# Three of four down products as seven block products with sums of blocks

### Which function is being tuned?

```python
for i in range(DEPTH_2):
    ...
    h = layer_norm(ALPHA * h + y, ln_g[i, 0], ln_b[i, 0])
    u = jnp.square(jax.nn.relu(h @ w_up[i])) @ w_down[i]
    h = layer_norm(ALPHA * h + u, ln_g[i, 1], ln_b[i, 1])
    h = h + jax.nn.sigmoid(h @ w_ple_gate[i]) * (p[i] @ w_ple[i])
```

### Which lines change?

In three of the four quarters the down product (512 tokens x 1024 hidden by 1024 hidden x 1024 features) is cut into 2 x 2 blocks on all sides and made of seven block products in place of eight, in Winograd's form of Strassen's scheme. One block product is 24 matmuls of 512 columns and reads one 128x2048 weight operand. VectorE makes the sums of the activation blocks (`pair_second`) and adds each product to one or two blocks of the result (`take`). GpSimd makes three sums of weight blocks (`w_sum`), VectorE the fourth (`last_w_sum`), and ScalarE and VectorE split all four. A third slot of split weights is added, the kept copies of X become the buffers of the weight sums, and the loop over the quarters is written out.

```diff
+SEVEN_QS = 3
+        A11, S3, S2, S4, S1, A12, A22 = range(7)
+        B11, T1, T2, B22, T3, B21, T4 = range(7)
+        PRODUCTS = ((A11, (4, 5)), (S1, (6, 7)), (S2, (2, 3)), (S4, (6, 7)), (S3, (0, 1)), (A12, (4, 5)), (A22, (0, 1)))
+        NEEDS = {A11: 1, S1: 2, S2: 3, S4: 3, S3: 4, A12: 2, A22: 2}
...
+                W_SUM = [X[:, 0:2, :].rearrange("p a b -> p (a b)"), X[:, 2:4, :].rearrange("p a b -> p (a b)")]
+                SLOTS = [(wh[cu % 2], wl[cu % 2]), (wh[1 - cu % 2], wl[1 - cu % 2]), tuple(wide)]
...
     GpSimd
+                        def split_for(q, n, k):
+                            i = 11 * q + n
+                            if i > 2:
+                                pool.wait_ge(w_used.h, used0 + i - 2)
+                            landed(k)
...
+                        def w_sum(q, n, a, b):
+                            for quarter in pieces(4):
+                                x = pool.tensor_tensor(W_SUM[n % 2][:, quarter], a[:, quarter], b[:, quarter], ALU.subtract)
+                            x.then_inc(rest["w_sums"].h, 1)
+                            pool.wait_ge(*at("w_sums", 3 * q + n + 1))
+                        def seven(q):
+                            k = cu + 8 * q
+                            even, odd = raw[k % RAW], raw[1 - k % RAW]
+                            for j in (2, 3):
+                                split_for(q, j, k + j).then_inc(w_split.h, 1)
+                            x = split_for(q, 4 + B11, k + 4)
+                            landed(k + 5)
...
+                            w_sum(q, 0, odd, even)
+                            pool.sem_inc(w_split.h, 1)
+                            landed(k + 6)
+                            w_sum(q, 1, even, W_SUM[0])
+                            pool.wait_ge(*at("w_dve", 5 * q + 1))
+                            w_sum(q, 2, even, odd)
+                            pool.sem_inc(w_high.h, 1)
+                            pool.sem_inc(w_split.h, 1)
+                            split_for(q, 4 + B22, k + 6).then_inc(w_split.h, 1)
+                            split_for(q, 4 + B21, k + 7).then_inc(w_split.h, 1)
+                            for j in range(2):
+                                split_for(q + 1, j, k + 8 + j).then_inc(w_split.h, 1)
...
     TensorE
+                        def product(q, n):
+                            a, banks = PRODUCTS[n]
+                            (h, x) = SLOTS[(11 * q + 4 + n) % 3]
+                            if n in (B11, B22, B21):
+                                arrived(pe, 8 * q + cu + 4 + (0, 0, 0, 2, 0, 3)[n])
+                            else:
+                                pe.wait_ge(*at("w_dve", 5 * q + {T1: 1, T2: 2, T3: 3, T4: 5}[n]))
+                            for j in range(2):
+                                b = PS[banks[j]][:, :]
...
+                                for k in range(4):
+                                    if j == 0 and n < 5:
+                                        pe.wait_ge(*at("up_low", 16 * q + 4 * k + NEEDS[a]))
+                                    tok = slice(P * j, P * j + P)
+                                    ah, al = (y[:, 0, tok] for y in operands(a, 1, k))
+                                    c = slice(512 * k, 512 * k + 512)
+                                    r = three(b, ((ah, al), (h[:, c], x[:, c])), k == 0, k == 3)
...
     ScalarE
+                        def w_high_part(q, n):
+                            k = {T1: 0, T2: 1, T3: 2, T4: 3}[n]
+                            i = 11 * q + 4 + n
...
+                            act.wait_ge(w_used.h, used0 + i - 2)
+                            nc.scalar.activation(SLOTS[i % 3][0][:, :], W_SUM[k % 2], ACT.Copy).then_inc(rest["w_act"].h, 1)
...
+                        for q in range(SEVEN_QS):
+                            for i in range(3):
+                                pair(q, i)
+                            w_high_part(q, T1)
+                            pair(q, 3)
+                            for n in (T2, T3, T4):
+                                w_high_part(q, n)
...
     VectorE
+                            summed(1, v.tensor_tensor(SA[:, 1:3, :], halves(R[1][:, :]), halves(o[:, :]), ALU.mult))
+                            summed(2, v.tensor_tensor(s1, a22, e[:, second], ALU.add))
+                            summed(3, v.tensor_tensor(o[:, first], s1, e[:, first], ALU.subtract))
+                            summed(4, v.tensor_tensor(o[:, second], a12, o[:, first], ALU.subtract))
+                            summed(5, v.tensor_tensor(e[:, second], a22, o[:, first], ALU.subtract))
+                            low_part(q, i, 2, operands(S1, 3, i), SA[:, :, :])
+                            low_part(q, i, 3, operands(S2, 2, i), halves(o[:, :]))
+                            low_part(q, i, 4, operands(S3, 1, i), e[:, second].unsqueeze(1))
...
+                        def w_low_part(q, n):
+                            k = {T1: 0, T2: 1, T3: 2, T4: 3}[n]
+                            h, x = SLOTS[(11 * q + 4 + n) % 3]
+                            dve.wait_ge(*at("w_act", 4 * q + k + 2))
+                            v.tensor_tensor(x[:, :], W_SUM[k % 2], h[:, :].bitcast(F32), ALU.subtract).then_inc(rest["w_dve"].h, 1)
+                        def last_w_sum(q):
+                            k = cu + 8 * q + 7
+                            dve.wait_ge(raw_in[k % RAW].h, 16 * ((k - k % RAW) // RAW + 1))
+                            v.tensor_tensor(W_SUM[1], raw[k % RAW][:, :], W_SUM[1], ALU.subtract).then_inc(rest["w_dve"].h, 1)
...
+                        for q in range(SEVEN_QS):
+                            if q:
+                                take(q - 1, 6)
+                            for i in range(3):
+                                pair_first(q, i)
+                                pair_second(q, i)
+                            w_low_part(q, T1)
+                            pair_first(q, 3)
+                            pair_second(q, 3)
+                            w_low_part(q, T2)
...
+                            take(q, 0)
+                            take(q, 1)
+                            w_low_part(q, T3)
+                            last_w_sum(q)
+                            take(q, 2)
+                            take(q, 3)
+                            w_low_part(q, T4)
+                            take(q, 4)
+                            take(q, 5)
```

More of the change, by code:

```diff
@@ L92, in layer_rest_chunks @@
     for q in range(4):
-        parts += [f_chunks(up[:, 1024 * q:1024 * (q + 1)]), t_chunks(down[1024 * q:1024 * (q + 1)])]
+        d = down[1024 * q:1024 * (q + 1)]
+        parts += [f_chunks(up[:, 1024 * q:1024 * (q + 1)]), block_chunks(d) if q < SEVEN_QS else t_chunks(d)]
     g = t_chunks(gate)
@@ L362, in f_tile @@
         def f_tile(psum, slot, m, xh=XTh, xl=XTl):
+            h, x = (wh[slot], wl[slot]) if isinstance(slot, int) else slot
             for k in range(KT):
                 c = slice(256 * k + P * m, 256 * k + P * m + P)
-                last = three(psum, ((wh[slot][:, c], wl[slot][:, c]), (xh[:, k, :], xl[:, k, :])), k == 0, k == KT - 1)
+                last = three(psum, ((h[:, c], x[:, c]), (xh[:, k, :], xl[:, k, :])), k == 0, k == KT - 1)
             return last
@@ L504, in begin @@
                 g_b.base += TT
+                for s in (turned, high, low):
+                    s.base += 2 * TT
         def toeplitz(eng, dst, table, off, w, sig):
@@ L874, in build @@
         rest = {k: signal("rest_" + k) for k in (
-            "stats", "rstd", "rows", "turned", "high", "low", "relu", "square", "up_high", "up_low",
+            "stats", "rstd", "rows", "relu", "square", "up_high", "up_low", "sums", "w_sums", "w_act", "w_dve",
             "down_taken", "gate", "ple_kept", "x_new", "x_turned", "x_high", "x_low", "p_in", "p_high", "p_low", "vectors")}
+        rest.update(turned=turned_rows, high=rows_high, low=rows_low)
         DOWN_QS = 4
+        A11, S3, S2, S4, S1, A12, A22 = range(7)
+        B11, T1, T2, B22, T3, B21, T4 = range(7)
+        PRODUCTS = ((A11, (4, 5)), (S1, (6, 7)), (S2, (2, 3)), (S4, (6, 7)), (S3, (0, 1)), (A12, (4, 5)), (A22, (0, 1)))
+        NEEDS = {A11: 1, S1: 2, S2: 3, S4: 3, S3: 4, A12: 2, A22: 2}
         def layer_rest(layer, vecs, turn):
@@ L900, in up_bank @@
                 def up_bank(q, u):
-                    return PS[2 + u if isinstance(q, int) and q == 0 and u in (2, 3) else u % 4]
+                    return PS[(0, 1, 4, 5)[u] if q == 0 and u < 4 else (2, 3, 0, 1)[u % 4]]
                 def blocks(x):
@@ L944, in _ @@
                     def _(sp):
-                        sp.dma_start(pT[:, :, :], t["p_2"][layer].rearrange("(k p) s -> p k s", p=P)).then_inc(rest["p_in"].h, 16)
-                        sp_stream(sp, 41)
+                        for k in range(c0 + AHEAD + RAW, cu + 8 * SEVEN_QS + 2):
+                            if k > cu + 2 and (k - cu) % 8 == 1:
```

(143 more changed lines are left out.)

137 lines of the change are left out of this document (82 added, 55 removed).

### What does the profiler show before the change?

One profiled execution on the slowest core, in us unless ns is written; L12 is line 12 of the kernel. 1 busy time (PEld: TensorE's weight loads), 2 busy tenths in 40 slices (PEclk: granted clock), 3 DMA queues, 4 the chain that ended last, 5 costly groups with the idle time before them and its releaser, 6 DMA issues. The chain is left out here.

```text
span 3863.4 us, 50909 instructions
## 1 busy us (share of the span) xinstructions
PE 3597.6 (93%) x19658; PEld 2933.2 (76%) x19658; DVE 1525.5 (39%) x2601; ACT 909.0 (24%) x2424; POOL 2086.0 (54%) x1809
## 2 busy tenths in 40 slices
PE   8999997899998999999858999988999999889999
PEld 6787883687776888878756888776888878678887
DVE  5522316887255311243374221336311334531113
ACT  2333333223135110011151111134100123511101
POOL 5555540634642566656654666642666654256665
PEclk9999995988998999999978999998999999899999
DMA  3236880243221222222202222221222222122222
GB/s 134 95 111 103 100 122 32 104 116 103 105 80 52 104 98 96 90 89 87 87 2 82 88 98 98 87 88 70 78 99 98 93 94 88 55 96 95 98 98 77
DMA packets 96733, 346.76 MB, mean 90 GB/s; under 512 B 27414, under 2 KB 46230, under 8 KB 61720
## 3 DMA queue, kind: packets, MB, share of 16 engines
q1 hardware_dynamic: 84176, 318.31, 27.5%
q10 hardware_dynamic: 12360, 25.70, 1.9%
HBM read 320.90 MB, written 18.87 MB: 88 GB/s over the span
## 5 line engine op out<-in xcount | busy, mean ns | idle before, releaser
L319 POOL TENSOR_TENSOR wl<-raw,wh 128x512 fp32r<-128x512 f32 x1076 | 1388.9, 1322 | 21.8
L315 POOL CAST wh<-raw 128x1024 fp32r<-128x1024 f32 x538 | 558.2, 1067 | 1418.1 <-PE bank L360 1106.1
L358 PE MATMUL bank<-XTh,wh 128*128 128x512 f32 (+1 forms) x2448 | 951.0, 388 | 39.7 <-DVE XTl L1207 15.1
L359 PE MATMUL bank<-XTh,wl 128*128 128x512 f32 (+1 forms) x2448 | 936.4, 383 | 0.0
L360 PE MATMUL bank<-XTl,wh 128*128 128x512 f32 (+1 forms) x2448 | 936.0, 382 | 0.0
L358 PEld LDWEIGHTS bank<-XTh,wh 128*128 128x128 f32 x2448 | 468.8, 191 | 149.1 <-issue 26.5
L360 PEld LDWEIGHTS bank<-XTl,wh 128*128 128x128 f32 x2448 | 468.0, 191 | 89.5
L359 PEld LDWEIGHTS bank<-XTh,wl 128*128 128x128 f32 x2448 | 468.6, 191 | 84.0
L359 PE MATMUL bank<-wh,HTl 128*128 128x512 f32 x1024 | 403.4, 394 | 0.0
L358 PE MATMUL bank<-wh,HTh 128*128 128x512 f32 x1024 | 401.7, 392 | 0.0
L360 PE MATMUL bank<-wl,HTh 128*128 128x512 f32 x1024 | 397.5, 388 | 0.0
(11 more groups left out here) (374 smaller groups left out, 4012.5 us busy)
## 6 DMA issues: line engine op xcount, KB each, us to landing
raw<-in_weights SPq DMA_DIRECT2D x270, 1024.0 KB, 4.8
B<-bias_d ACTq DMA_DIRECT2D x8, 1024.0 KB, 5.6
B<-bias_a ACTq DMA_DIRECT2D x8, 512.0 KB, 13.2
bias_d<-O SPq DMA_DIRECT2D x16, 256.0 KB, 21.0
MO<-HS SPq DMA_DIRECT2D x64, 64.0 KB, 2.7
bc<-in_ln_g ACTq DMA_DIRECT2D x8, 512.0 KB, 6.4
bc<-in_ln_b ACTq DMA_DIRECT2D x8, 512.0 KB, 7.6
X<-in_x SPq DMA_DIRECT2D x4, 512.0 KB, 8.1
```

The costliest lines, as they stand in the source:

```text
L315: x = pool.tensor_copy(wh[s][:, half], raw[r][:, half])
L319: x = pool.tensor_tensor(wl[s][:, quarter], raw[r][:, quarter], wh[s][:, quarter].bitcast(F32), ALU.subtract)
L358: nc.tensor.matmul(psum, sh, mh, start=first, stop=False)
L359: nc.tensor.matmul(psum, sl, mh, start=False, stop=False)
```

### What were the times without the change?

| | before |
|---|---|
| time, median of 3 | 3860.22 us |
| the profiled execution: time | 3865.52 us |
| the profiled execution: span | 3863.4 us |
| TensorE (PE) busy | 3597.6 us, 93% |
| GpSimd (POOL) busy | 2086.0 us, 54% |
| VectorE (DVE) busy | 1525.5 us, 39% |
| ScalarE (ACT) busy | 909.0 us, 24% |
| mean granted TensorE clock | 0.948 |

### Did it help?

New time over old: 1.0049, so close to no change.

The kernel after takes 3882.91 us (median of 8 runs, 3878.85 to 3886.5), the kernel before 3864.02 us (median of 8, 3852.15 to 3869.97). The ratio is 1.0049, with a 95% interval of 1.0040 to 1.0059: slower by half a per cent. The profiled execution has a span of 3878.8 us against 3863.4 us.

What follows compares the result with a forecast made beforehand. TensorE was taken to set the time: 81.5 us of matmuls plus 6.2 us of waiting made 87.7 us per quarter, 8 us more over twelve, plus 2 us for third-quarter sums, giving 3870 us (3822 to 3915).

Steps and rivals of the forecast that it cites:

- The saving: TensorE in each of 12 quarters: 24 matmuls fewer, 5.4 us each, 65 us in all, leaving 81.5 us per quarter.
- The contention between VectorE and GpSimd: Both working from SBUF: 512-column pieces take 1.79 us in place of 0.68, so a 2048-wide low part costs VectorE about 7.
- The place of the wait: TensorE wants S1 near 51 us and T2 near 55; T2's low part ends at 60, so it waits some 6 us.
- the 6.2 us of the sum: TensorE's wait per quarter, added to 81.5 us of matmuls to give 87.7 us, 0.7 more than before.
- The other side: GpSimd often waiting while VectorE works from SBUF: low parts 3 to 4 us, wait 2.5 us per quarter, 3825 us; faster 0.36.

### Why was the prediction right, and where it was not?

**The outcome.** I forecast 3870 us, 10 us slower, and the time rose by 18.9 us to 3882.91 us. The direction and the range (3822 to 3915) held. The main cause: the change takes 65.4 us of matmuls away, but TensorE waits 5.3 to 6.1 us in each of the twelve changed quarters, 66.9 us in all, for GpSimd's split of B22 (the weight operand of the fourth of the seven products), and starts matmuls at half the rate for some us behind each wait, 24.7 us more. With 22 matmuls that nobody reads put into each wait and nothing else changed the kernel took 3861.3 us, a draw with the kernel before (3863.2 us beside it). With VectorE's instructions on weight sums cut to an eighth of their columns it took 3793.4 us, and that wait fell to 2.0 us in all.

**The saving: right.** I took 5.4 us per quarter for 24 matmuls less, from the distance of 0.2265 us between them. Where the waits were gone, a quarter lasted 82.1 us against 87.47 us, 5.3 us less.

**The contention between VectorE and GpSimd: the mechanism right, the payer wrong.** I read from the gate's stretch that a 512-column subtraction of VectorE takes 1.79 us in place of 0.68 when both engines work from SBUF, and scaled it to 7 us for 2048 columns. Those columns are one instruction, and it took 2.43 us on average over the 48 low parts, and 3.3 us for the last sum. GpSimd paid instead: its groups of four, 5.0 us alone, took 7.84 us beside one such instruction and 9.15 us beside two. With each of VectorE's instructions cut into four short ones they took 4.2 to 6.9 us together, and GpSimd's four for B22 5.4 us. The step that failed is the scaling of a short instruction's time by its columns. The Trainium skill, SBUF — State Buffer, section "Who interferes with whom", says that a VectorE instruction with two SBUF inputs contends with a GpSimd instruction that reads SBUF, and that issue order decides who blocks. The traces agree with the first: it was beside VectorE's two-input instructions that GpSimd's groups grew to 7.84 and 9.15 us, while VectorE's additions with one operand in PSUM stayed at 0.68 us beside a busy GpSimd. For the second, the rows fit turns taken by whole instructions (a short one of VectorE waits as long for its turn as a wide one), but no run here shows the lock itself.

**The place of the wait: wrong, its size nearly right.** I had VectorE's low part of T2 (the third product's weight operand) ready 60 us into the quarter and TensorE, which wants it near 55, waiting 6 us for it and for S1, the second product's activations. T2 ready at 60 and wanted near 55 make 5 us; where the 6.2 us of the sum comes from is not worked out, and with 5 us the forecast would have been some 14 us lower, a draw. In the trace T2's low part ends 52.6 us into the quarter (at 1455.9 us, where the quarter's first up tile starts at 1403.3), before TensorE wants it near 54.5. The wait of 5.4 us in that quarter is one product later, before B22. I had followed that chain on GpSimd only for its busy time, 65 us of 81.5, and called it fitting. I also had GpSimd idle while VectorE makes the low part of T3 (the fifth product's weight operand) and the last weight sum; in the trace it is busy throughout, with B22's subtractions. From the split of B11, the first weight operand, to that of B22 the chain has to run in one row: it cannot start before the second up chunk's slot is free, it waits 4.9 us for a load, and its sums for T2 and T3 and B22's subtractions lose 8.1 us to VectorE (1.1, 2.8 and 4.1 us over the 5.0 of each). With nearly all of the contention taken out of the chain, by short instructions of VectorE, the kernel took 3793.4 us. With T2's sum made before the wait for the load it took 3803.1 us, and TensorE's waits for splits fell from 66.9 to 11.8 us; in the second quarter that run also lost some 3 us less to VectorE, so it does not take out the load's wait alone. The contention and the load's wait together make the wait of 5 to 6 us, and taking out either brings it to 1.5 us or less. That the 6 us forecast and the 5.3 to 6.1 us measured are alike is chance: they stand in different places and have different causes.

**The clock: missing.** I priced a wait by its length. Behind each wait 6 to 14 matmuls started 0.42 us apart in place of 0.23, at a granted clock of 0.67 in a window of 4 us, that is with part of it at 1.2 GHz. This is the term that turns a draw into the half per cent: with the waits filled the time fell by 21.6 us. It also makes the right direction partly luck. Without the slow starts the kernel is a draw, where my sum had it 10 us slower: I had put the wait at 6.2 us per quarter (5.7 measured, from start to start), and had not seen that a wait of 7.2 us in all before the change would go. These errors and the missing clock point opposite ways. The Trainium skill, TensorE: Matmul & The Clock Gate, section "HAM oscillation — how this bites in real kernels", describes a kernel that falls back to half clock behind each wait for a DMA. This case's trace agrees, with waits for a split in place of a DMA: it does so after each of the twelve waits of 5.3 to 6.1 us, and no longer once 22 matmuls fill them. With the waits filled, and with T2's sum made earlier, TensorE still waited 0.3 to 1.5 us for a split in each changed quarter, and there the granted clock stayed at 1.00.

**The other side: real.** I gave 3825 us for the case that VectorE's low parts take 3 to 4 us and the wait is 2.5 us. The low parts were even shorter and the wait was not, since the time had moved to GpSimd.

### What carries over to other kernels?

When a stage is re-tiled into smaller products, follow the chain that prepares their operands from slot to slot with its loads; the preparing engine's busy share (65 of 81.5 us here) does not show that the chain is on time. Where VectorE and GpSimd both work from SBUF, ask which of them has slack, and cut VectorE's instructions accordingly: wide ones made GpSimd pay, while short ones made VectorE pay much more (337 us in place of 156) and gave GpSimd little back (894 us in place of 913). Price a wait of TensorE of 5 us with what follows it, here 1.4 to 2.9 us at half clock.

### What was not expected of the hardware?

- The width of VectorE's instruction shifts who pays: in the quarter shown 2048 columns as one instruction took 2.3 to 3.4 us, as four 4.2 to 6.9 us, while GpSimd's four subtractions for B22 fell from 9.15 to 5.39 us and the next two groups rose from 5.1 to 6.8 and 6.7 us.
- GpSimd's casts, one input each, are held back as well: with T2's sum made earlier, 4.09 and 4.41 us for two in place of 2.03, where they fall beside VectorE's wide instructions (the low part of T2 and the last weight sum).
- 264 more matmuls of 512 columns, put where TensorE would wait, made the kernel 21.6 us faster.
